# Interleaving the first two weight panels of a streaming-encoder step, on eight cores

## The chip, the cores and the metric

The kernel runs on the 8 cores of one Trainium2 chip. Every core runs the same program on its own share of the tokens; nothing is exchanged between cores. The metric is the device time in microseconds (us) of the slowest core; lower is better. A profile is taken from one execution, on its slowest core.

## The reference

One layer (DEPTH = 1) of a gated trunk with four token mixers, for 2048 prompt tokens and 64 sample tokens, D_MODEL = 1024, W_BR = 512:

```python
h = rmsnorm(x, g_pre[l])
proj = h @ w_in[l]
(a_u, a_v, a_z, b_a, b_b, b_z, c_x, c_z, d_b, d_c, d_x, d_z, gate_logits) = jnp.split(proj, SPLITS, axis=-1)
v_n = layernorm(a_v, ln_v_g[l], ln_v_b[l])
out_a = gmlp_spatial(a_u, v_n, w_s[l], b_s[l]) * jax.nn.silu(a_z)
glu = b_a * jax.nn.sigmoid(b_b)
...
merged = gates[:, :, 0] * (out_a @ w_branch[l, 0])
merged = merged + gates[:, :, 1] * (out_b @ w_branch[l, 1])
...
y = merged @ w_out[l]
x = x + rmsnorm(y, g_post[l])
```

## The kernel before, in words

Each core holds 324 columns of its own tokens (halo, 8 sample tokens, 256 prompt tokens; NB = 324) and 64 more sample tokens (the "chunk"). Channels lie on the 128 partitions, so x is eight k-tiles of 128 x 324. The weights come as 106 units of 128 x 1024, in the order of the list UNITS: the first eight are the panels BB and BA of the convolution branch, in turn; then four V units; then all others. A ring of SLOTS = 7 buffers holds them.

Each fp32 product is made of three matmuls on a high and a low part: high weight by high x, high weight by low x, low weight by high x. ScalarE rounds a weight to its high part (`high`, L480; in halves `high_half`, L485); VectorE subtracts it to get the low part (`low`, L625; `low_half`, L631). For the first eight units (u < EARLY) x is taken as it comes, times g_pre (`first_high`, L519; `first_low`, L753), and the row factor of the RMSNorm is multiplied in afterwards, on the accumulated result (`scale_first`, L660). One k-tile of a panel is three matmuls (L1061).

The row factor is made meanwhile. ScalarE squares x (`square`, L523), VectorE adds the squares up (`add_squares`, L757), TensorE sums them over partitions (`all_squares`, job "R", L1015), VectorE adds eps (L638), GpSimd takes the inverse root (L410), VectorE sets up a diagonal (L651), and TensorE spreads it to all partitions (`spread`, job "RB", L1024). Two constants say at which (unit, k-tile) TensorE issues these two jobs:

```python
R_AT, RB_AT = (2, 6), (3, 4)
```

When the spread factor is there, VectorE copies it (x_sum, L790), scales unit 0 (`scale_first(0)`), and then makes the normalised x for all later units: `xs` (L800), its low part `h_lo` (L806, L809), the chunk (L793, L795, L810), with the low parts of units 5, 6 and 7 in between. Behind that stand `scale_first(1)`, `low(8)`, and the walk through the units that makes the gates, the convolution taps, the layer norm of V and the pooled branch. Every engine's program is written out in order by hand; each engine runs its own in that order, with semaphores between them.

All loads are issued by SyncE in one order. Unit 0 and unit 1 (HALVED = 2) are loaded in halves, the x tiles in five pieces (X_PARTS). Six PSUM banks (RING) take the accumulators in turn, so unit 6 needs the bank of unit 0 and unit 7 the bank of unit 1, free once `scale_first` has read them.

TensorE begins with 13 dummy products on constants (`keep_clock`, L1115; each is two matmul instructions in the trace) and has more of them at the places in FILL.

Of the kernel before, what the change touches and what calls it, by code (L numbers as in the profile page):

```python
# [23 lines left out]
ALU = mybir.AluOpType  # L24
# [3 lines left out]
P = 128  # L28
# [45 lines left out]

R_AT, RB_AT = (2, 6), (3, 4)

# [85 lines left out]

HALVED = 2


# [21 lines left out]
def build(nc, x_t, xc_t, w_all, cols, bs_rows, lnv_rows, ws_t, pool_w, y_t, states_out, v_s):  # L187
# [97 lines left out]
    w_landed = [sem(f"w_landed{s}") for s in range(SLOTS)]  # L285
    half_landed = [sem(f"half_landed{n}") for n in range(2 * HALVED)]
    half_hi_done, half_lo_done = sem("half_hi_done"), sem("half_lo_done")
    w_hi_done, w_lo_done = sem("w_hi_done"), sem("w_lo_done")
# [65 lines left out]
    def _(sp):  # L354
# [5 lines left out]

        def load_half(u, half):
            n = slice(half * WB, (half + 1) * WB)
            sp.dma_start(w_raw[u][:, n], w_all[u, :, n]).then_inc(half_landed[2 * u + half], 16)

        def load_x(n):
            k = slice(*X_PARTS[n])
            sp.dma_start(xa[:, k, :], x_t[:, k, :]).then_inc(x_loaded[n], 16)

        load_x(0)
        load_half(0, 0)  # L370
        load_x(1)
        load_x(2)
        load_half(0, 1)
        load_x(3)
        load_x(4)
        for half in range(2):
            load_half(1, half)
        load(HALVED)
# [94 lines left out]
    def _(act):  # L473
        def high(u):

            s = u % SLOTS
            act.wait_ge(w_landed[s], 16 * (u // SLOTS + (s >= HALVED)))
            if u >= SLOTS:
                act.wait_ge(acc_done, UNIT_DONE[u - SLOTS])
            act.activation(w_hi[s][:, :], w_raw[s][:, :], ACT.Copy).then_inc(w_hi_done, 1)  # L480

        def high_half(u, half):
            act.wait_ge(half_landed[2 * u + half], 16)
            n = slice(half * WB, (half + 1) * WB)
            act.activation(w_hi[u][:, n], w_raw[u][:, n], ACT.Copy).then_inc(half_hi_done, 1)  # L485

# [30 lines left out]
        def first_high(k):  # L517
            act.wait_ge(x_loaded[X_PART[k]], 16)
            act.activation(xg_hi[:, k, :], x[:, k, :], ACT.Copy, scale=xa[:, k, 0:1]).then_inc(xg_hi_done, 1)  # L519
# [7 lines left out]
        first_high(0)  # L527
        high_half(0, 0)
        for k in range(1, CT):
            first_high(k)  # L530
        high_half(0, 1)
        for k in range(CT, KT):
            first_high(k)
        high_half(1, 0)
        high_half(1, 1)
        square(0)
        high(2)
        square(1)
        act.wait_ge(x_chunk_loaded, 16)
        act.activation(x_sq[:, :, NB:NH], xc[:, :, :], ACT.Square).then_inc(squared, 1)  # L540
        for u in range(3, READY):
            high(u)
# [77 lines left out]
    def _(dve):  # L620
# [5 lines left out]

        def low_half(u, half):

            dve.wait_ge(half_hi_done, 2 * u + half + 1)
            n = slice(half * WB, (half + 1) * WB)  # L630
            dve.tensor_tensor(w_lo[u][:, n], w_raw[u][:, n], f(w_hi[u])[:, n], ALU.subtract).then_inc(half_lo_done, 1)  # L631

# [127 lines left out]
        first_low(0)  # L760
        low_half(0, 0)
        for k in range(1, CT):
            first_low(k)
        low_half(0, 1)
        for k in range(CT, KT):
            first_low(k)
        low_half(1, 0)
        low_half(1, 1)
        dve.wait_ge(squared, 1)
        add_squares(0, 2, 2, own)  # L770
        low(2)
        dve.wait_ge(squared, 2)
# [18 lines left out]
        dve.drain()  # L791
        scale_first(0)
        dve.tensor_tensor(xs[:, :, chunk], xc[:, :, :], xa[:, :, 0:1].to_broadcast([P, KT, DEC]), ALU.mult)  # L793
        dve.drain()
# [18 lines left out]
        for u, (name, ph, i) in enumerate(UNITS):  # L813
# [29 lines left out]
            if name not in ("G", "BR") and u >= EARLY:  # L843
                dve.wait_ge(acc_done, DONE[key])
            if 0 < u < EARLY:
                scale_first(u)
# [142 lines left out]
    def _(pe):  # L989
# [127 lines left out]
        LATE = 6  # L1117
        FILL = {(0, 4): 3, (0, 6): 3, (1, 0): 2, (1, 4): 1}
        pe.wait_ge(consts_set, 1)
        keep_clock(13)  # L1120
        for u, (name, ph, i) in enumerate(UNITS):
            s = u % SLOTS
# [11 lines left out]
            if u >= HALVED and u != AT["O", 0, 1]:  # L1134
                pe.wait_ge(w_lo_done, u - HALVED + 1)
            if name == "V":
                values(i, s)
# [26 lines left out]
            elif u < EARLY:  # L1164
                def before(k):
                    keep_clock(FILL.get((u, k), 0))
                    if u < HALVED and k % CT == 0:
                        pe.wait_ge(half_lo_done, 2 * u + k // CT + 1)
                    if u == 0:
                        pe.wait_ge(xg_ready, k + 1)  # L1170
                    if (u, k) == R_AT:
                        all_squares()
                    if (u, k) == RB_AT:
                        spread("RB", "R", NH)

# [104 lines left out]
```

## Time and profile before

| what | value |
|---|---|
| median of 3 runs | 354.41 us (353.89 to 356.8) |
| profiled execution, its own time | 354.19 us |
| its span on the slowest core (core 5) | 352.0 us |
| spans of all cores | 350.3 to 352.0 us |
| TensorE busy | 335.1 us (95%) |
| VectorE busy | 276.9 us (79%) |
| ScalarE busy | 209.2 us (59%) |
| HBM read and write over the span | 168 GB/s |

The profiled execution's own time is 2.19 us longer than its span. Busy shares are means over the whole span; which engine holds up the others has to be read stretch by stretch.

### The profile page before, as it was taken

Reading aid. Unit: us, or ns where it says so; the run is one execution under the profiler, and the core shown is the slowest. Engines: PE = TensorE matmul, PEld = TensorE weight load, DVE = VectorE, ACT = ScalarE, POOL = GpSimd, SP = SyncE. Lnnn points to the kernel's source line nnn. Section 1 sums busy time; section 2 is a strip of 40 time slices with the busy share of each in tenths; the row PEclk is TensorE's granted clock in tenths of the full one; section 3 lists DMA queues with packets and bytes.
Section 4 is the critical chain, followed back from the end, with each engine's and each line's share of the span. In section 5 each row is a group of like instructions: output and inputs, shape, how many; then the busy total and the mean of one; then the engine's idle time right before and its main releaser. Section 6 shows DMA issues by size and latency. Waiting matters only on the chain.

```text
span 352.0 us, 6747 instructions; the slowest of 8 cores (350.3 to 352.0 us)
## 1 busy us (share of the span) xinstructions
PE 335.1 (95%) x2586; PEld 328.8 (93%) x2586; DVE 276.9 (79%) x415; ACT 209.2 (59%) x359; POOL 50.8 (14%) x57
## 2 busy tenths in 40 slices
PE   7999899999889999999999999999999999999970
PEld 6899788999889999999999999999999999999970
DVE  2768989998888787779888998999967667886534
ACT  3864278336534788885677688888645576564210
POOL 0011331114333000000000200000000003254003
PEclk9899999999999999999999999999999999999996
DMA  6999533554434465555555565555555555553003
GB/s 158 328 309 257 162 119 122 179 181 155 144 120 142 159 196 180 182 181 179 181 179 182 181 201 183 179 180 182 182 175 181 182 179 180 179 180 120 2 0 123
DMA packets 18207, 59.66 MB, mean 169 GB/s; under 512 B 1984, under 2 KB 3392, under 8 KB 18176
## 3 DMA queue, kind: packets, MB, share of 16 engines
q1 hardware_dynamic: 18176, 59.24, 52.3%
q8 instruction: 20, 0.33, 0.4%
q14 instruction: 11, 0.09, 0.1%
HBM read 57.83 MB, written 1.40 MB: 168 GB/s over the span
## 4 chain that ended last, share of the span: by engine, by line
PE 74%; DVE 13%; DVEq 6%; issue 2%; DMA 2%; POOL 1%; ACTq 0%; SPq 0%; ACT 0%
PE acc L1061 71%; DVE w_lo L625 4%; DMA xa<-in_x_t 2%; DVEq L690 1%; DVEq L661 1%; DVE xs L800 1%; DVEq L708 1%; DVE win L689 1%; DVEq L719 1%; PE pair L1115 1%; DVE scaled L660 1%; DVE v_n L839 1%; PE acc L1042 1%; ACTq L574 0%; DVE h_lo L806 0%
## 5 line engine op out<-in xcount | busy, mean ns | idle before, releaser
L1061 PE MATMUL acc<-h_hi,w_hi 128*128 128x264 f32 (+2 forms) x544 | 155.8, 286 | 1.0 <-DVEq L708 1.0
L1061 PE MATMUL acc<-h_hi,w_lo 128*128 128x264 f32 (+2 forms) x544 | 155.3, 285 | 0.0
L1061 PE MATMUL acc<-h_lo,w_hi 128*128 128x264 f32 (+2 forms) x544 | 155.1, 285 | 0.0
L625 DVE TENSOR_TENSOR w_lo<-w_raw,w_hi 128x1024 fp32r<-128x1024 f32 x102 | 127.9, 1262 | 10.5 <-issue 1.8
L480 ACT ACTIVATE w_hi<-w_raw 128x1024 fp32r<-128x1024 f32 x102 | 107.2, 1054 | 28.7 <-DMA w_raw<-in_w_all 24.4
L1061 PEld LDWEIGHTS acc<-h_hi,w_hi 128*128 128x128 f32 x544 | 102.3, 188 | 1.2 <-DVE w_lo L625 1.2
L1061 PEld LDWEIGHTS acc<-h_lo,w_hi 128*128 128x128 f32 x544 | 102.4, 188 | 0.1
L1061 PEld LDWEIGHTS acc<-h_hi,w_lo 128*128 128x128 f32 x544 | 102.3, 188 | 0.0
L514 ACT ACTIVATE tap<-glu,col 128x256 f32<-128x256 f32 x120 | 51.0, 497 | 2.7 <-DVEq L860 1.6
L718 DVE TENSOR_TENSOR pair<-pair,tap 128x1024 f32<-128x1024 f32 x29 | 35.6, 1226 | 3.7 <-ACT tap L514 2.6
L1061 PE MATMUL acc<-out_hi,w_hi 128*128 128x264 f32 x128 | 36.4, 284 | 0.0
L1061 PE MATMUL acc<-out_hi,w_lo 128*128 128x264 f32 x128 | 36.3, 284 | 0.0
L1061 PE MATMUL acc<-out_lo,w_hi 128*128 128x264 f32 x128 | 36.2, 283 | 0.0
L424 POOL TENSOR_TENSOR out_lo<-res,out_hi 128x264 fp32r<-128x264 f32 x16 | 17.3, 1079 | 118.9 <-ACT out_hi L502 118.9
L1061 PE MATMUL acc<-xg_hi,w_hi 128*128 128x324 f32 x64 | 21.6, 338 | 3.1 <-DVEq L661 1.7
L1061 PEld LDWEIGHTS acc<-out_lo,w_hi 128*128 128x128 f32 x128 | 24.0, 188 | 0.0
L1061 PEld LDWEIGHTS acc<-out_hi,w_hi 128*128 128x128 f32 x128 | 24.0, 188 | 0.0
L1061 PEld LDWEIGHTS acc<-out_hi,w_lo 128*128 128x128 f32 x128 | 24.0, 188 | 0.0
L1061 PE MATMUL acc<-xg_hi,w_lo 128*128 128x324 f32 x64 | 20.3, 317 | 0.0
L1061 PE MATMUL acc<-xg_lo,w_hi 128*128 128x324 f32 x64 | 20.3, 317 | 0.0
L491 ACT ACTIVATE sig<-acc,col 128x264 f32<-128x264 f32 x24 | 11.3, 471 | 14.3 <-PE acc L1061 14.3
L410 POOL TENSOR_TENSOR r_col<-r_in,nhalf 88x3 f32<-88x3 f32 (+1 forms) x3 | 2.7, 906 | 114.2 <-DVEq L645 92.8
(157 smaller groups left out, 411.2 us busy)
## 6 DMA issues: line engine op xcount, KB each, us to landing
w_raw<-in_w_all SPq DMA_DIRECT2D x102, 512.0 KB, 3.3
w_raw<-in_w_all SPq DMA_DIRECT2D x4, 256.0 KB, 8.0
xa<-in_x_t SPq DMA_DIRECT2D x3, 325.0 KB, 7.4
out_y_t<-xa SPq DMA_DIRECT2D x3, 264.0 KB, 2.7
lnv<-in_lnv_rows SPq DMA_DIRECT2D x1, 512.0 KB, 8.8
col<-in_cols SPq DMA_DIRECT2D x1, 370.0 KB, 11.4
xa<-in_x_t SPq DMA_DIRECT2D x2, 162.5 KB, 4.5
bsx<-in_bs_rows SPq DMA_DIRECT2D x1, 272.0 KB, 6.4
```

The lines of the kernel that those rows point to most:

```text
L424: pool.tensor_tensor(lo[:, c, :], src, f(hi)[:, c, :], ALU.subtract).then_inc(res_lo_done, 1)
L480: act.activation(w_hi[s][:, :], w_raw[s][:, :], ACT.Copy).then_inc(w_hi_done, 1)
L491: return act.activation(sig[:, SIG[key] % SIGS, 0:n], src, ACT.Sigmoid, bias=bias)
L514: ins = act.activation(tap[:, t % 2, c, :], glu[:, c, at:at + PT], ACT.Copy, scale=c1("conv_w", c * CK + t))
L625: dve.tensor_tensor(w_lo[s][:, :], w_raw[s][:, :], f(w_hi[s]), ALU.subtract).then_inc(w_lo_done, 1)
L660: dve.tensor_tensor(scaled[:, u % SCALED, :], bank(UNITS[u], NB), x_sum[:, 0:NB], ALU.mult).then_inc(scaled_ready, 1)
L661: dve.drain().then_inc(free(UNITS[u]), 1)
L689: dve.tensor_tensor(dst[:, 2 * d - 1:CL], src[:, 2 * d - 1:CL], src[:, d - 1:CL - d], ALU.add)
L690: dve.drain()
L708: dve.drain().then_inc(free(job), 1)
L718: dve.tensor_tensor(dst, conv_ps, tap[:, t % 2, :, :], ALU.add).then_inc(tap_used, 1)
L1061: ins = pe.matmul(bank(key, n), wt[s][:, wk], part[:, k, c0:c0 + n], start=(k == 0 and m == 0), stop=(k == nk - 1 and m == 2))
```

## The change

The first two units are computed together: two k-tiles of unit 0, the same two k-tiles of unit 1, and so on. Their weights come in six pieces (W_PIECES: unit, first and last k-tile), which lie between the pieces of x in SyncE's order, and ScalarE and VectorE split them in that order. On both of these engines unit 2 now stands ahead of the squares, and on ScalarE unit 3 ahead of the chunk's squares. `scale_first(1)` stands directly behind `scale_first(0)`. The dummy products are fewer (5 instead of 9 behind the first 13), and the two jobs of the row factor stand six k-tiles later in TensorE's program. The diff, cut to its core, has in this order the constants, the loads on SyncE, and the programs of ScalarE, VectorE and TensorE:

```diff
-R_AT, RB_AT = (2, 6), (3, 4)
+R_AT, RB_AT = (3, 4), (4, 2)
...
 HALVED = 2
+W_PIECES = [(0, 0, 4), (1, 0, 4), (0, 4, 6), (1, 4, 6), (0, 6, 8), (1, 6, 8)]
...
+        def load_piece(n):
+            u, a, b = W_PIECES[n]
+            sp.dma_start(w_raw[u][:, a * P:b * P], w_all[u, :, a * P:b * P]).then_inc(piece_landed[n], 16)
...
         load_x(0)
-        load_half(0, 0)
+        load_piece(0)
         load_x(1)
+        load_piece(1)
         load_x(2)
-        load_half(0, 1)
+        load_piece(2)
         load_x(3)
+        load_piece(3)
+        load_piece(4)
         load_x(4)
-        for half in range(2):
-            load_half(1, half)
+        load_piece(5)
         load(HALVED)
...
         first_high(0)
-        high_half(0, 0)
-        for k in range(1, CT):
-            first_high(k)
-        high_half(0, 1)
-        for k in range(CT, KT):
-            first_high(k)
-        high_half(1, 0)
-        high_half(1, 1)
+        high_piece(0)
+        first_high(1)
+        high_piece(1)
+        first_high(2)
+        first_high(3)
+        high_piece(2)
+        first_high(4)
+        first_high(5)
+        high_piece(3)
+        high_piece(4)
+        first_high(6)
+        first_high(7)
+        high_piece(5)
+        high(2)
         square(0)
-        high(2)
         square(1)
+        high(3)
         act.wait_ge(x_chunk_loaded, 16)
         act.activation(x_sq[:, :, NB:NH], xc[:, :, :], ACT.Square).then_inc(squared, 1)
-        for u in range(3, READY):
+        for u in range(4, READY):
             high(u)
...
         first_low(0)
-        low_half(0, 0)
-        for k in range(1, CT):
-            first_low(k)
-        low_half(0, 1)
-        for k in range(CT, KT):
-            first_low(k)
-        low_half(1, 0)
-        low_half(1, 1)
+        low_piece(0)
+        first_low(1)
+        low_piece(1)
...
+        first_low(6)
+        first_low(7)
+        low_piece(5)
+        low(2)
         dve.wait_ge(squared, 1)
         add_squares(0, 2, 2, own)
-        low(2)
         dve.wait_ge(squared, 2)
         add_squares(4, 6, 2, own)
...
         scale_first(0)
+        scale_first(1)
...
-            if 0 < u < EARLY:
+            if 1 < u < EARLY:
                 scale_first(u)
             if u == 1:
                 low(READY - 1)
...
-        FILL = {(0, 4): 3, (0, 6): 3, (1, 0): 2, (1, 4): 1}
+        FILL = {2: 2, 4: 2, 6: 1}
         pe.wait_ge(consts_set, 1)
         keep_clock(13)
+        for k in range(0, KT, 2):
+            keep_clock(FILL.get(k, 0))
+            for u in range(HALVED):
+                def before(kk):
+                    pe.wait_ge(piece_lo_done, 1 + max(n for n, (v, a, b) in enumerate(W_PIECES) if v == u and a <= kk < b))
+                    pe.wait_ge(xg_ready, kk + 1)
+
+                panel(UNITS[u], u, 0, KT, xg_hi, xg_lo, 0, NB, before, range(k, k + 2))
...
+            if u < HALVED:
+                continue
...
                 def before(k):
-                    keep_clock(FILL.get((u, k), 0))
-                    if u < HALVED and k % CT == 0:
-                        pe.wait_ge(half_lo_done, 2 * u + k // CT + 1)
-                    if u == 0:
-                        pe.wait_ge(xg_ready, k + 1)
                     if (u, k) == R_AT:
                         all_squares()
```

TensorE's program around the row factor's first job ("R", the eight small matmuls on x_sq). The number behind w_hi is the ring buffer, 69 being unit 0, so 71 is unit 2 and 72 unit 3. Before:

```order
L1061 MATMUL acc<-xg_hi,w_hi_71 128x324
L1061 MATMUL acc<-xg_lo,w_hi_71 128x324
L1061 MATMUL acc<-xg_hi,w_lo_64 128x324
L1015 MATMUL pair<-ones_dm,x_sq 97x1 x8
L1061 MATMUL acc<-xg_hi,w_hi_71 128x324
L1061 MATMUL acc<-xg_lo,w_hi_71 128x324
```

After:

```order
L1077 MATMUL acc<-xg_hi,w_hi_72 128x324
L1077 MATMUL acc<-xg_lo,w_hi_72 128x324
L1077 MATMUL acc<-xg_hi,w_lo_65 128x324
L1031 MATMUL pair<-ones_dm,x_sq 97x1 x8
L1077 MATMUL acc<-xg_hi,w_hi_72 128x324
L1077 MATMUL acc<-xg_lo,w_hi_72 128x324
```

The job stood behind six k-tiles of unit 2 and stands behind all eight of unit 2 and four of unit 3.

VectorE's program from the last pieces of units 0 and 1 to the first steps that use the spread factor (w_lo_62 is unit 0). Before:

```order
L631 TENSOR_TENSOR w_lo_63<-w_raw_56,w_hi_70 128x512 x2
L757 TENSOR_TENSOR x_sq<-x_sq 128x2x324
L625 TENSOR_TENSOR w_lo_64<-w_raw_57,w_hi_71 128x1024
L757 TENSOR_TENSOR x_sq<-x_sq 128x2x324 x2
L625 TENSOR_TENSOR w_lo_65<-w_raw_58,w_hi_72 128x1024
L757 TENSOR_TENSOR x_sq<-x_sq 128x4x64
L757 TENSOR_TENSOR x_sq<-x_sq 128x2x64
L625 TENSOR_TENSOR w_lo_66<-w_raw_59,w_hi_73 128x1024
L638 TENSOR_SCALAR r_in<-pair 97x4
L651 TENSOR_TENSOR diag<-col,r_col 97x388
L790 COPY x_sum<-pair 128x324
L660 TENSOR_TENSOR scaled<-acc,x_sum 128x324
```

After:

```order
L641 TENSOR_TENSOR w_lo_63<-w_raw_56,w_hi_70 128x256
L634 TENSOR_TENSOR w_lo_64<-w_raw_57,w_hi_71 128x1024
L767 TENSOR_TENSOR x_sq<-x_sq 128x2x324 x3
L634 TENSOR_TENSOR w_lo_65<-w_raw_58,w_hi_72 128x1024
L767 TENSOR_TENSOR x_sq<-x_sq 128x4x64
L767 TENSOR_TENSOR x_sq<-x_sq 128x2x64
L634 TENSOR_TENSOR w_lo_66<-w_raw_59,w_hi_73 128x1024
L648 TENSOR_SCALAR r_in<-pair 97x4
L661 TENSOR_TENSOR diag<-col,r_col 97x388
L805 COPY x_sum<-pair 128x324
L670 TENSOR_TENSOR scaled<-acc,x_sum 128x324 x2
```

Unit 2's low part stands ahead of all three additions of squares, and two panels are scaled behind the copy.

TensorE's program at the end of the first four k-tiles. Before:

```order
L1061 MATMUL acc<-xg_hi,w_hi_69 128x324
L1061 MATMUL acc<-xg_lo,w_hi_69 128x324
L1061 MATMUL acc<-xg_hi,w_lo_62 128x324
L1115 MATMUL pair<-ones 128x128 x3
L1061 MATMUL acc<-xg_hi,w_hi_69 128x324
```

After:

```order
L1077 MATMUL acc<-xg_hi,w_hi_70 128x324
L1077 MATMUL acc<-xg_lo,w_hi_70 128x324
L1077 MATMUL acc<-xg_hi,w_lo_63 128x324
L1131 MATMUL pair<-ones 128x128 x2
L1077 MATMUL acc<-xg_hi,w_hi_69 128x324
```

The first four were k = 0 to 3 of unit 0 with three dummy products behind them, and are k = 0 and 1 of units 0 and 1 with two.

## Rows read from the trace of the kernel before

**Rows 1.** The page: busy time, share of the span and instructions of each engine.

```profile
PE 335.1 (95%) x2586; PEld 328.8 (93%) x2586; DVE 276.9 (79%) x415; ACT 209.2 (59%) x359; POOL 50.8 (14%) x57
```

**Rows 2.** Span and mean granted clock, two of eight cores.

```profile
core 5: 352.0 us, clock 0.985
...
core 7: 350.4 us, clock 0.987
```

**Rows 3.** Chain that ended last, core 5: start us, us, what.

```profile
10.14 1.65 PE acc L1061 x6
11.79 1.28 PE pair L1115 x6
...
14.45 0.67 PE pair L1115 x6
...
16.00 0.44 PE pair L1115 x4
...
18.21 0.22 PE pair L1115 x2
...
27.66 0.50 DVE x_sum L790
...
98.53 0.44 DVE t_left L881
...
99.01 0.38 PE acc L1040 x2
```

**Rows 4.** VectorE's timeline, core 7: start us, us, what, [idle before <- releaser].

```profile
25.57 0.49 DVE L790 COPY x_sum<-pair 128x324 f32<-128x324 f32 x1 [1.47 <-PE pair L1024]
...
96.48 0.43 DVE L881 TENSOR_TENSOR t_left<-t_left,acc 128x264 f32<-128x264 f32 x1
```

**Rows 5.** TensorE's timeline, core 5.

```profile
20.04 0.31 PE L1061 MATMUL acc<-xg_hi,w_hi 128*128 128x324 f32 x1
...
22.72 1.45 PE L1015 MATMUL pair<-ones_dm,x_sq 128*97 128x1 f32 x16
...
26.80 0.82 PE L1024 MATMUL pair<-diag,ones 97*128 97x388 f32 x2
...
41.83 0.39 PE L1061 MATMUL acc<-xg_hi,w_hi 128*128 128x324 f32 x1 [1.66 <-DVEq L661]
```

**Rows 6.** By stretch, core 5: stretch, length, PE busy (x), granted clock, DMA share, GB/s.

```profile
10.50:12.00 1.50, 1.50 (x8) 0.54 1.07 297
...
42.00:46.00 4.00, 4.00 (x27) 1.00 0.21 79
```

**Rows 7.** The first of these stretches on core 7.

```profile
10.50:12.00 1.50, 1.50 (x13) 1.00 1.02 373
```

**Rows 8.** ScalarE's timeline, core 5.

```profile
7.73 0.57 ACT L519 ACTIVATE xg_hi<-xa 128x324 fp32r<-128x324 f32 x1 [0.67 <-DMA xa<-in_x_t]
8.93 1.02 ACT L519 ACTIVATE xg_hi<-xa 128x324 fp32r<-128x324 f32 x2 [0.64 <-DMA xa<-in_x_t]
...
14.48 1.27 ACT L523 ACTIVATE x_sq<-xa 128x1296 f32<-128x1296 f32 x1
15.66 1.04 ACT L480 ACTIVATE w_hi<-w_raw 128x1024 fp32r<-128x1024 f32 x1
```

**Rows 9.** VectorE's timeline, core 5.

```profile
17.91 1.75 DVE L757 TENSOR_TENSOR x_sq<-x_sq 128x648 f32<-128x648 f32 x2
...
30.44 1.23 DVE L625 TENSOR_TENSOR w_lo<-w_raw,w_hi 128x1024 fp32r<-128x1024 f32 x1
...
41.16 0.48 DVE L660 TENSOR_TENSOR scaled<-acc,x_sum 128x324 f32<-128x324 f32 x1
...
64.13 0.68 DVE L824 TENSOR_TENSOR acc<-acc,v_low 64x512 f32<-64x512 f32 x1
```

**Rows 10.** SyncE's timeline, core 5: the issue of unit 2's load.

```profile
5.67 0.62 SPq L359 DMA_DIRECT2D w_raw<-in_w_all  x1
```

**Rows 11.** DMA issues, same load: KB each, median us from issue to landing.

```profile
w_raw<-in_w_all SPq DMA_DIRECT2D x1, 512.0 KB, 9.6
```

More of the change, by code:

```diff
@@ L285, in build @@
     w_landed = [sem(f"w_landed{s}") for s in range(SLOTS)]
-    half_landed = [sem(f"half_landed{n}") for n in range(2 * HALVED)]
-    half_hi_done, half_lo_done = sem("half_hi_done"), sem("half_lo_done")
+    piece_landed = [sem(f"piece_landed{n}") for n in range(len(W_PIECES))]
+    piece_hi_done, piece_lo_done = sem("piece_hi_done"), sem("piece_lo_done")
     w_hi_done, w_lo_done = sem("w_hi_done"), sem("w_lo_done")
@@ L359, in load @@
             sp.dma_start(w_raw[u % SLOTS][:, :], w_all[u, :, :]).then_inc(w_landed[u % SLOTS], 16)
-        def load_half(u, half):
-            n = slice(half * WB, (half + 1) * WB)
-            sp.dma_start(w_raw[u][:, n], w_all[u, :, n]).then_inc(half_landed[2 * u + half], 16)
+        def load_piece(n):
+            u, a, b = W_PIECES[n]
+            sp.dma_start(w_raw[u][:, a * P:b * P], w_all[u, :, a * P:b * P]).then_inc(piece_landed[n], 16)
         def load_x(n):
@@ L480, in high, with high_piece @@
             act.activation(w_hi[s][:, :], w_raw[s][:, :], ACT.Copy).then_inc(w_hi_done, 1)
[L482 to L485, printed above, removed]
+        def high_piece(n):
+            u, a, b = W_PIECES[n]
+            act.wait_ge(piece_landed[n], 16)
+            act.activation(w_hi[u][:, a * P:b * P], w_raw[u][:, a * P:b * P], ACT.Copy).then_inc(piece_hi_done, 1)
         def sigmoid(key, src, n, bias=0.0):
@@ L625, in low, with low_piece @@
             dve.tensor_tensor(w_lo[s][:, :], w_raw[s][:, :], f(w_hi[s]), ALU.subtract).then_inc(w_lo_done, 1)
[L627 to L631, printed above, removed]
+        def low_piece(n):
+            u, a, b = W_PIECES[n]
+            c = slice(a * P, b * P)
+            dve.wait_ge(piece_hi_done, n + 1)
+            dve.tensor_tensor(w_lo[u][:, c], w_raw[u][:, c], f(w_hi[u])[:, c], ALU.subtract).then_inc(piece_lo_done, 1)
         def add_eps(job, n):
@@ L760, in _ @@
         first_low(0)
-        low_half(0, 0)
-        for k in range(1, CT):
-            first_low(k)
-        low_half(0, 1)
-        for k in range(CT, KT):
-            first_low(k)
-        low_half(1, 0)
-        low_half(1, 1)
+        low_piece(0)
+        first_low(1)
+        low_piece(1)
+        first_low(2)
+        first_low(3)
+        low_piece(2)
+        first_low(4)
+        first_low(5)
+        low_piece(3)
+        low_piece(4)
+        first_low(6)
+        first_low(7)
+        low_piece(5)
+        low(2)
         dve.wait_ge(squared, 1)
         add_squares(0, 2, 2, own)
-        low(2)
         dve.wait_ge(squared, 2)
```

## The prediction

> **What bounds the kernel now.** The page's first line [rows 1] says TensorE: 95% busy, its weight loads 93%. That is a mean over the span, so I read the chain that ended last, in order of time, on core 5, the slowest [rows 2]. It has three stretches. From 10.14 it is TensorE without a pause, through units 0, 1 and 2 and half of 3, up to the matmul that spreads the row factor, begun at 26.80 [rows 5]. At 27.66 it passes to VectorE, with the copy of that factor. It comes back to TensorE only at 99.01, behind the `t_left` product that VectorE began at 98.53 [rows 3]. From there it is mostly TensorE to the end.
>
> The middle stretch is the one to understand, since the change's largest visible effect (the wait of 1.66 us at 41.83 for the bank of unit 1 [rows 5]) lies inside it, on an engine that does not end it. A second core tests that reading. On core 7 the copy starts at 25.57 and `t_left` at 96.48 [rows 4]: 70.91 us. On core 5 it is 27.66 to 98.53 [rows 3]: 70.87 us. So one core is 2.09 us ahead at the copy, still 2.05 us ahead at the end of the stretch, and its span is 1.6 us shorter (350.4 against 352.0 [rows 2]). VectorE needs 70.9 us from the copy whatever the rest does, and when the copy starts sets the end.
>
> Why is core 5 late at the copy? Its clock was granted at 0.54 from 10.5 to 12 [rows 6], nearly the lower of the two levels (1.2 of 2.4 GHz); on core 7 it was 1.00 there [rows 7]. On core 5 six dummy matmuls took 1.28 us in that stretch and 0.67 us behind it, and two k-tiles of a panel 1.65 us [rows 3], where six k-tiles take 22.72 - 20.04 = 2.68 us later [rows 5], 0.447 us each.
>
> **The change part by part.** The question is only when the copy of the row factor starts. It stands behind the spread on TensorE, the spread six k-tiles behind the squares, and the squares at a fixed place in the program.
>
> *Where interleaving starts to differ.* Up to k = 1 of unit 0 nothing moves. x's second piece is landed at 7.73 [rows 8]. Then came x's third piece, 325 KB, used from 8.93 [rows 8]; now a weight piece of 256 KB stands in that place, so it lands no later. Its high part takes about half of 1.04 us [rows 8], its low part about half of 1.23 us [rows 9], so TensorE has k = 0 of unit 1 at about 10.1 at the latest (8.93 + 0.5 + 0.6); I take 10.1. Before, TensorE began k = 2 of unit 0 at 10.14 [rows 3]. In either kernel 14 k-tiles of the two units are then left, so the interleaving by itself starts nothing earlier.
>
> *Those 14 k-tiles.* Before, TensorE ran through them without a wait until unit 2 at 20.04 [rows 3, 5]. After, it should not wait either: all bytes of x and of both units together are the same as before, and they were landed and split on ScalarE when it began the squares at 14.48 [rows 8]; add two subtractions on VectorE and the last weights are there at about 15.3. TensorE gets to the last two pairs at about 17 to 18 (worked out below). The two extra issues on SyncE and the smaller pieces are covered by that margin; if it were gone, each us would count in full. What does shrink is the dummy work: 18 matmuls before, 1.28 + 0.67 + 0.44 + 0.22 = 2.61 us [rows 3]; after, ten: four in the slow stretch at 1.28 / 6, six at 0.67 / 6, so 0.85 + 0.67 = 1.52. That gives back 1.09 us (0.5 if the slow stretch catches all ten, 1.5 if none). Unit 2 starts at 20.04 - 1.09 = 18.95.
>
> *Unit 2's own weights.* Its load was issued at 5.67 and landed 9.6 later, 15.27 [rows 10, 11], with the same bytes ahead of it as now. High part 1.04, low part 1.23, as it now stands ahead of the squares: 17.6. Hidden behind TensorE at 18.95. The price is paid by the squares: ScalarE does them at 16.3 to 18.7 (two of 1.2 each [rows 8]) and not from 14.48. Then VectorE adds (three of 0.87 us [rows 9]), takes unit 3's low part (about 21.7) and adds the chunk's: ready at 22.6. Unit 3 starts at 18.95 + 3.57 = 22.5, so this is hidden, with less than a us to spare.
>
> *The row factor's two jobs.* Before, six k-tiles of unit 2 lay between 20.04 and the squares at 22.72 [rows 5]: 2.68 us. After, there are twelve: 18.95 + 5.36 = 24.31. That is 2.68 - 1.09 = 1.59 us later. From the squares to the spread there were six k-tiles (two of unit 2, four of unit 3), 22.72 to 26.80 [rows 5], and there are six again (four of unit 3, two of unit 4), so the spread is at 28.39 and the copy starts at 29.25, also 1.59 us later.
>
> *The second panel scaled early.* It is taken from 41.16, where it took 0.48 [rows 9] plus a drain, and put 13 us earlier in the same stretch on VectorE. Nothing is removed, so 70.9 us stay 70.9. The wait of 1.66 us on TensorE [rows 5] goes, but another comes: unit 5's low part, done at 30.44 + 1.23 = 31.67 [rows 9], moves by 1.59 and by the 0.6 of the scaling put ahead, to 33.9. TensorE asks for it at about 31.4 (28.39, six k-tiles, and some 0.3 for the spread itself), so it waits 2.5 us at unit 5. Unit 8 starts about when it did, behind unit 8's low part, which keeps its place behind the copy. TensorE is not the engine that ends this stretch, so that costs nothing.
>
> **Sum.** + 2.68 (squares six k-tiles later) - 1.09 (fewer dummies) + 0 (all else) = + 1.59 us on the core that decides. The profiled execution took 354.19, of which 352.0 is the span, and the median is 354.41, so within 0.2 of it. 354.19 + 1.59 = 355.8.
>
> **The rivals.**
>
> *The clock stays up on every core.* The low stretch hit core 5 and not core 7, so it is not certain to hit the slowest one. At full clock the 14 k-tiles take 14 x 0.447 = 6.3 us and the dummies 1.1: unit 2 could start at 17.5, its weights allow 17.6, and unit 3 waits for its low part to 21.7. The squares are then at 21.7 + 1.79 = 23.5, and all is 0.75 us later than on core 5 before: 354.9. What speaks for my forecast is that the opening up to 10.1, after which the level fell, is left as thin as it was.
>
> *TensorE is the bound after all: faster.* If TensorE's gaps counted, the 1.09 and the 1.66 us would both be saved: 354.19 - 2.75 = 351.4. For it speaks the 95%; against it, that the stretch of 70.9 us was equal on two cores that were 2 us apart at its start, and that TensorE would then have used its lead. The Trainium skill, page "Perfetto Trace Analysis", section "Identifying the Most-Contended Engine", says to improve the engine with the highest occupancy, for TensorE by the share of its weight loads. By that rule this rival holds; the chain of this trace disagrees for the 71 us in which the change acts.
>
> *The new wait lowers the clock: slower.* 2.5 us without work at unit 5 could bring the low level back; of such a stretch before [rows 3, 5] one sees 0.61 us lost on six dummies and 0.76 on two k-tiles, and I take 1.9 for a whole one, so 354.19 + 1.59 + 1.9 = 357.7. It counts only if TensorE then ends V later than VectorE first reads V, at 64.13 [rows 9] before. V's four units, from about 45.4, are some 15 us (estimate: 64 matmuls of 512 columns, at 0.149 us for 324), so there are over 3 us to lose before it decides. The 1.66 us wait at 41.83 was followed by a clock of 1.00 [rows 6]. The Trainium skill, page "TensorE: Matmul & The Clock Gate", section "HAM oscillation — how this bites in real kernels", says that a TensorE kept waiting for data is throttled and starts its next work cold; at 1.66 us the trace does not show it, and of a wait of 2.5 us there is no row.
>
> *The interleaving does not hold up.* If the smaller pieces came over 2 us later than their bytes say, TensorE would wait at k = 6 and the copy would go back with it: at 1 us beyond the margin, 356.8.
>
> **How the numbers follow.** Forecast 0.62; full clock 0.22; TensorE bound 0.05; low clock again 0.04; late pieces 0.04; the rest, 0.03, is scatter. Time: 355.8. Bounds of the forecast: dummies give back 0.5 to 1.5 and the 14 k-tiles start up to 0.1 either way, 1.1 to 2.3 us. The runs lie up to 0.4 either side. The full-clock case less that scatter is 354.5, the forecast's upper bound with it 356.9; so 354.5 to 356.9. A measurement of this kernel tells 1%, 3.5 us, from no change: faster would be below 350.9, slower above 357.9. Every case lies inside, the low clock just so: faster 0.02, same 0.94, slower 0.04.
>
> **What would show it.** In the changed kernel's profile: unit 2 on TensorE at 18.5 to 19.3 on a core with a low stretch; squares at about 24.3, spread at 28.4, copy at 29.2; 70.9 us from there to `t_left`, about 100.1; no wait at unit 7 and one of about 2.5 us at unit 5. It would be wrong if the copy came at 27.7 or earlier, if the 70.9 us shrank with the earlier scaling, or if the end stayed while the copy moved.

## The result, and the profile after

The changed kernel takes 358.51 us (median of four runs, 357.31 to 360.05) against 354.15 us of the kernel before on the same chip: a ratio of 1.0114, 95% interval 1.0081 to 1.0146. By the medians it is slower by 4.4 us, where 1.6 was forecast. In some executions of most of these kernels cores of one die or of both are held at a lower clock, in the two traces that show it for some 158 us from about 100 us on; those executions are left out of every ratio here.

Span and clock of the slowest core in the changed kernel, as in [rows 2]:

```profile
core 1: 356.6 us, clock 0.977
```

The other seven have 352.4 to 355.2 us. VectorE's timeline on core 1, from the splitting of unit 2 to the `t_left` product, answers to [rows 4] and [rows 9] (start us, us, instruction, idle before and what ended it):

```profile
19.03 1.23 DVE L634 TENSOR_TENSOR w_lo<-w_raw,w_hi 128x1024 fp32r<-128x1024 f32 x1 [2.51 <-ACT w_hi L483]
...
24.18 0.79 DVE L767 TENSOR_TENSOR x_sq<-x_sq 128x256 f32<-128x256 f32 x2
...
31.11 0.49 DVE L805 COPY x_sum<-pair 128x324 f32<-128x324 f32 x1 [1.45 <-PE pair L1040]
31.68 1.13 DVE L670 TENSOR_TENSOR scaled<-acc,x_sum 128x324 f32<-128x324 f32 x2
...
101.59 0.43 DVE L897 TENSOR_TENSOR t_left<-t_left,acc 128x264 f32<-128x264 f32 x1
```

The copy of the row factor starts at 31.11, where the forecast was 29.25 and [rows 3] had 27.66. From there to `t_left` it is 70.48 us, against 70.87 in [rows 3]. On the eight cores that stretch is 70.47 to 70.50 us, though the copy starts anywhere from 28.21 (core 0) to 31.45 (core 3). So the reading of the bound holds: the copy sets when the middle of the program ends.

The profiled execution took 358.54, of which 356.6 is the span. Against the one before it is 4.35 longer: the copy + 3.45 (31.11 - 27.66), the stretch to `t_left` - 0.39, the rest of the program + 1.54 (356.6 - 101.59 against 352.0 - 98.53), the time outside the span - 0.25. The third term is not of the change. TensorE's timeline on core 1, late in the program:

```profile
307.43 0.39 PE L1077 MATMUL acc<-out_hi,w_hi 128*128 128x264 f32 x1 [1.04 <-POOL out_lo L427]
```

and the chain behind that wait (start us, us, what):

```profile
299.47 4.96 DMA w_raw<-in_w_all
...
304.45 1.06 ACT w_hi L483
...
305.90 1.48 POOL out_lo L427
...
307.43 12.64 PE acc L1077 x102
```

A weight that landed late held up ScalarE, GpSimd and TensorE for a us. On the other seven cores the rest takes 253.2 to 254.2. A rest of 255.0 and more also turns up on single cores of kernels that keep the old order of loads (below: 255.1 on core 0 with the two jobs alone, 256.0 on core 2 with the dense halves), so it is taken as scatter that fell on the core with a late copy. Only this execution left a trace; that the other three are made up in the same way is not shown.

What the change did is the copy's 3.45, less the 0.39. TensorE on core 1, as in [rows 5]:

```profile
20.31 0.41 PE L1077 MATMUL acc<-xg_hi,w_hi 128*128 128x324 f32 x1 [1.06 <-DVE w_lo L634]
...
24.32 0.42 PE L1077 MATMUL acc<-xg_hi,w_hi 128*128 128x324 f32 x1 [0.19 <-DVE w_lo L634]
...
26.18 0.59 PE L1031 MATMUL pair<-ones_dm,x_sq 128*97 128x1 f32 x6
...
30.25 0.82 PE L1040 MATMUL pair<-diag,ones 97*128 97x388 f32 x2
...
35.81 0.41 PE L1077 MATMUL acc<-xg_hi,w_hi 128*128 128x324 f32 x1 [2.06 <-DVE w_lo L634]
```

Unit 2 starts at 20.31, not 18.95, after a wait of 1.06 for its low part; unit 3 waits another 0.19. From the squares (26.18) to the copy it is 4.93, as it was (27.66 - 22.72 = 4.94). No wait is left at unit 7, and 2.06 us stand at unit 5.

Why unit 2's weights are late is read on two engines. SyncE on core 1, which answers to [rows 10]:

```profile
3.05 0.43 SPq L364 DMA_DIRECT2D w_raw<-in_w_all  x1
3.52 1.93 SPq L368 DMA_DIRECT2D xa<-in_x_t  x1
...
7.89 0.69 SPq L360 DMA_DIRECT2D w_raw<-in_w_all  x1
```

ScalarE on core 1, as in [rows 8]:

```profile
6.46 0.63 ACT L488 ACTIVATE w_hi<-w_raw 128x512 fp32r<-128x512 f32 x1 [2.43 <-DMA w_raw<-in_w_all]
...
17.94 1.06 ACT L483 ACTIVATE w_hi<-w_raw 128x1024 fp32r<-128x1024 f32 x1 [2.04 <-DMA w_raw<-in_w_all]
18.91 2.44 ACT L526 ACTIVATE x_sq<-xa 128x1296 f32<-128x1296 f32 x2
```

SyncE's seventh issue, x's fourth piece, took 1.93 us in place of some 0.43, and unit 2's load went out at 7.89, where [rows 10] has 5.67. It landed at 17.9 instead of 15.27, and the squares stand behind it: 18.91 instead of 14.48 [rows 8]. VectorE's sums are done at 24.97 (24.18 + 0.79), where 22.6 was forecast. Cores 3, 5 and 7 show the same (issues of 1.8 us, unit 2 landed at 17.5 to 17.9). On the other four no issue takes over 1.2 us, and unit 2 lands at 15.0 to 17.2.

On cores 3 and 5 a second thing comes on top. By stretch, core 5: stretch, length, busy time of PE, PEld, DVE, ACT and POOL (instructions), granted clock, DMA share, GB/s:

```profile
10.50:12.00 1.50, 1.48 (x5) 1.49 (x6) 1.19 (x3) 1.32 (x4) 0.00 (x0) 0.50 1.06 354
12.00:14.00 2.00, 2.00 (x10) 2.00 (x10) 1.85 (x5) 1.35 (x4) 0.00 (x0) 0.50 0.87 196
14.00:16.50 2.50, 2.50 (x11) 2.50 (x11) 0.75 (x3) 1.33 (x3) 0.00 (x0) 0.50 0.89 312
```

The clock is at the lower level (0.50, 1.2 of 2.4 GHz) up to 16.50. In the kernel before, the third of these stretches on the same core was at the higher:

```profile
14.00:16.50 2.50, 2.50 (x21) 2.50 (x21) 2.02 (x3) 2.50 (x3) 0.00 (x0) 1.00 0.96 349
```

Eleven matmuls in place of 21, then. So on core 5 TensorE comes to unit 2 at 20.78 (core 3: 21.13) by itself and waits for no weight.

### The profile page after: what moved, and what is told of

It reads as the page before. It is cut to its first block, busy times and chain, and to the rows that moved or that the text cites. A ratio compares the mean times of both kernels' runs of the same rounds, so it can differ in the third digit from the quotient of the medians.

```text
span 356.6 us, 6751 instructions; the slowest of 8 cores (352.4 to 356.6 us)
## 1 busy us (share of the span) xinstructions
PE 336.3 (94%) x2578; PEld 329.0 (92%) x2578; DVE 277.0 (78%) x417; ACT 209.5 (59%) x361; POOL 49.0 (14%) x57
## 2 busy tenths in 40 slices
DMA packets 18495, 59.66 MB, mean 167 GB/s; under 512 B 2016, under 2 KB 3936, under 8 KB 18464
## 4 chain that ended last, share of the span: by engine, by line
PE 68%; DVE 13%; DVEq 6%; DMA 4%; issue 2%; SPq 2%; ACT 1%; POOL 1%; ACTq 1%
PE acc L1077 66%; DVE w_lo L634 5%; DMA w_raw<-in_w_all 4%; DVEq L700 1%; SPq L368 1%; DVE xs L816 1%; DVEq L718 1%; DVE win L699 1%; SPq L364 1%; DVEq L729 1%; DVEq L671 1%; DVE scaled L670 1%; ACT x_sq L526 1%; DVE v_n L855 1%; ACT w_hi L483 1%
## 5 line engine op out<-in xcount | busy, mean ns | idle before, releaser
L634 DVE TENSOR_TENSOR w_lo<-w_raw,w_hi 128x1024 fp32r<-128x1024 f32 x102 | 127.8, 1260 | 14.7 <-ACT w_hi L483 6.9
L427 POOL TENSOR_TENSOR out_lo<-res,out_hi 128x264 fp32r<-128x264 f32 x16 | 15.5, 969 | 122.9 <-ACT out_hi L505 122.9
L1077 PE MATMUL acc<-xg_hi,w_hi 128*128 128x324 f32 x64 | 22.4, 350 | 5.4 <-DVE w_lo L634 3.3
L1077 PE MATMUL acc<-xg_hi,w_lo 128*128 128x324 f32 x64 | 21.1, 329 | 0.0
L1077 PEld LDWEIGHTS acc<-xg_hi,w_hi 128*128 128x128 f32 x64 | 12.9, 202 | 7.2 <-DVE w_lo L634 4.1
## 6 DMA issues: line engine op xcount, KB each, us to landing
w_raw<-in_w_all SPq DMA_DIRECT2D x2, 256.0 KB, 6.2
```

The costliest lines, as they stand in the source:

```text
L427: pool.tensor_tensor(lo[:, c, :], src, f(hi)[:, c, :], ALU.subtract).then_inc(res_lo_done, 1)
L634: dve.tensor_tensor(w_lo[s][:, :], w_raw[s][:, :], f(w_hi[s]), ALU.subtract).then_inc(w_lo_done, 1)
L1077: ins = pe.matmul(bank(key, n), wt[s][:, wk], part[:, k, c0:c0 + n], start=(k == 0 and m == 0), stop=(k == nk - 1 and m == 2))
```

## The experiments

All ratios are to the kernel before, run beside each kernel on its chip.

**The two jobs alone.** The kernel before, with only the places of the jobs changed:

```diff
-R_AT, RB_AT = (2, 6), (3, 4)
+R_AT, RB_AT = (3, 4), (4, 2)
```

> The kernel before with one edit: the row factor's two jobs six k-tiles later, at (3, 4) and (4, 2). Theory A (their place sets the start of the copy, and the copy sets the end): the squares 2.68 us later than in the kernel before, the copy too, 70.9 us from the copy to t_left as before, time 354.15 + 2.7 = 356.8, ratio 1.0076. Theory B (the changed kernel is slow because its loads land late, and the place of the jobs costs nothing): ratio 1.000 within 0.002.

1.0058, interval 1.0039 to 1.0078. The latest copy of the kernel before is on core 1:

```profile
27.67 0.50 DVE L790 COPY x_sum<-pair 128x324 f32<-128x324 f32 x1 [1.47 <-PE pair L1024]
```

The latest of this kernel is on core 1 too:

```profile
30.34 0.49 DVE L790 COPY x_sum<-pair 128x324 f32<-128x324 f32 x1 [1.48 <-PE pair L1024]
...
101.25 0.43 DVE L881 TENSOR_TENSOR t_left<-t_left,acc 128x264 f32<-128x264 f32 x1
```

It is 2.67 us later, and 70.91 us follow it. That 2.67 agrees with 2.68 so closely is luck, since core by core the copies are 0.6 to 3.3 us later. But from unit 2's start to the squares this kernel takes 5.39 us on core 1 (20.02 to 25.41), 2.7 more than before, and from there to the copy 4.93 as before. The term + 2.68 of the sum is confirmed.

**The jobs put back in the changed kernel.**

```diff
-R_AT, RB_AT = (3, 4), (4, 2)
+R_AT, RB_AT = (2, 6), (3, 4)
```

> The changed kernel with the two jobs back at (2, 6) and (3, 4). Theory A: the squares then wait only for the sums, which on the slow cores of the changed kernel were ready about 1.2 us before the squares began, so the copy starts some 1.2 us earlier there, time 358.5 - 1.2 = 357.3, ratio to the kernel before 1.009. Theory B: no change against the changed kernel, ratio 1.012. If the place were the whole loss, the ratio would be 1.004 or less.

1.0104, interval 1.0074 to 1.0135: nothing is won. On core 2, TensorE's two jobs:

```profile
25.03 2.73 PE L1031 MATMUL pair<-ones_dm,x_sq 128*97 128x1 f32 x16 [1.84 <-DVEq L796]
32.33 0.82 PE L1040 MATMUL pair<-diag,ones 97*128 97x388 f32 x2
```

Three stretches around them:

```profile
19.00:22.00 3.00, 2.84 (x20) 2.58 (x18) 2.65 (x3) 3.00 (x3) 0.00 (x0) 1.00 1.03 349
22.00:24.50 2.50, 1.19 (x9) 0.92 (x7) 2.42 (x4) 0.79 (x2) 0.00 (x0) 1.00 1.01 328
25.20:32.00 6.80, 6.80 (x32) 6.80 (x33) 1.95 (x3) 4.64 (x5) 1.02 (x1) 0.50 0.95 327
```

The squares now wait 1.84 us for their sums, which came no earlier, and after the wait TensorE is at the lower level for 6.8 us. The six k-tiles between the two jobs run at half speed, so the copy is at 33.18, 8.15 us behind the squares instead of 4.93. On seven of the eight cores the copy is 6.5 to 8.2 us behind the squares. So the later place of the jobs is not what costs the changed kernel: with sums that are ready at up to 25 us it could not run the squares much earlier. The Trainium skill, page "TensorE: Matmul & The Clock Gate", section "HAM oscillation — how this bites in real kernels", says that a TensorE kept waiting for data starts its next work cold, in an example with waits of 3 to 5 us for DMA; here the trace agrees, 1.00 ahead of the wait and 0.50 after it, with a wait of 1.84 us. Not every wait does it: with dense pieces (below) TensorE waits 1.57 us for unit 2 on core 7, and the clock stays up until 34.3, behind the wait at unit 5.

**Unit 1's weights ahead of the last x.** The kernel before, with the old halves in the new kind of order:

```diff
         load_x(1)
+        load_half(1, 0)
...
         load_x(3)
+        load_half(1, 1)
         load_x(4)
-        for half in range(2):
-            load_half(1, half)
```

> The kernel before with its nine loads of the opening in another order: the halves of unit 1 between the pieces of x (x0, unit 0 half 0, x1, unit 1 half 0, x2, unit 0 half 1, x3, unit 1 half 1, x4), same sizes, same count, compute order untouched. Theory B in its form that the order of the loads makes the queue stall: an issue on SyncE takes over 1.5 us on some cores as in the changed kernel (1.93 us at its seventh), unit 2 lands at 17 to 18 and not at 15.7 or earlier, copy 1 us or more later, ratio 1.003 or more. If the small pieces and the larger count (eleven for nine) make the stall: no issue over 0.9 us, unit 2 lands as before, ratio 1.000 to 1.003 (x lands later by 0.8 us, which TensorE sees in units 0 only).

1.0065, interval 1.0043 to 1.0088. Nothing but the order of nine loads differs, no piece is smaller, and TensorE's program is the old one. SyncE on core 3:

```profile
3.52 1.71 SPq L367 DMA_DIRECT2D xa<-in_x_t  x1
...
6.83 0.67 SPq L359 DMA_DIRECT2D w_raw<-in_w_all  x1
```

The same core by stretch:

```profile
10.50:12.00 1.50, 0.54 (x2) 0.54 (x3) 1.15 (x3) 1.50 (x4) 0.00 (x0) 0.50 1.05 403
12.00:17.00 5.00, 5.00 (x23) 5.00 (x21) 3.92 (x8) 4.19 (x8) 0.00 (x0) 0.50 1.03 325
```

The long issue is there, and the low stretch is on all eight cores, on three of them (3, 5, 6) 6.8 us long. Unit 2 starts at 20.8 to 22.6. Its weights, though, land at 14.3 to 15.5 on seven cores, as before. So the order makes the opening thin and brings the low clock, and the late landing of unit 2 needs something more.

**Four pieces instead of six.** The changed kernel, the last four pieces joined to two:

```diff
-W_PIECES = [(0, 0, 4), (1, 0, 4), (0, 4, 6), (1, 4, 6), (0, 6, 8), (1, 6, 8)]
+W_PIECES = [(0, 0, 4), (1, 0, 4), (0, 4, 8), (1, 4, 8)]
```

> The changed kernel with units 0 and 1 in four pieces of four k-tiles each, not six, in the same order among the pieces of x: nine loads, none of rows under 1.3 KB. Theory C (the small pieces and the larger count make unit 2 land late): unit 2 lands at 14.3 to 15.7 as it did with the same order of halves, and starts 1 to 2 us earlier on TensorE on the slow cores, copy of the slowest at about 30, ratio 1.007. Theory D (the order alone, unit 1 ahead of x, is to blame): no better than the changed kernel, ratio 1.011.

1.0079, interval 1.0065 to 1.0094. Unit 2's weights land at 14.7 to 15.9 on seven cores and 16.8 on core 7; the long issue stays (1.5 to 1.9 us on six cores), and so does the low stretch on cores 1, 4, 5 and 7. The two extra pieces set back unit 2's landing, not the opening. What they cost in time is not clear of the noise, since the interval overlaps that of the changed kernel.

**Pieces stored densely.** The changed kernel, its six pieces read from tensors of their own, in which the rows of a piece follow each other, instead of out of `w_all`, whose rows lie 4 KB apart:

```diff
-            sp.dma_start(w_raw[u][:, a * P:b * P], w_all[u, :, a * P:b * P]).then_inc(piece_landed[n], 16)
+            src = w_a[n, :, :] if n < 2 else w_b[n - 2, :, :]
+            sp.dma_start(w_raw[u][:, a * P:b * P], src).then_inc(piece_landed[n], 16)
```

> The changed kernel with its six pieces stored densely in memory (rows of one piece one behind the other) in place of rows with a pitch of 4 KB; nothing else changed. If the pitch made the early loads slow: 270 KB or more per us between 6 and 9 us where the changed kernel's slow cores had 180 to 240, unit 2 landed by 16, ratio 1.007 or less. If not: the same rates, ratio 1.011.

1.0047, interval 1.0032 to 1.0062. Core 7 has the latest copy. ScalarE there:

```profile
4.63 0.63 ACT L489 ACTIVATE w_hi<-w_raw 128x512 fp32r<-128x512 f32 x1 [0.45 <-DMA w_raw<-in_w_a]
...
16.03 1.06 ACT L484 ACTIVATE w_hi<-w_raw 128x1024 fp32r<-128x1024 f32 x1 [0.88 <-DMA w_raw<-in_w_all]
```

VectorE there:

```profile
29.25 0.50 DVE L806 COPY x_sum<-pair 128x324 f32<-128x324 f32 x1 [1.47 <-PE pair L1041]
```

The opening by stretch (the last column is GB/s):

```profile
5.00:9.00 4.00, 3.38 (x19) 3.12 (x19) 1.94 (x3) 1.61 (x4) 0.00 (x0) 1.00 0.90 242
10.50:12.00 1.50, 1.50 (x12) 1.48 (x11) 0.99 (x3) 1.28 (x3) 0.00 (x0) 1.00 0.95 307
```

The same two stretches of the changed kernel, core 7:

```profile
5.00:9.00 4.00, 2.69 (x14) 2.39 (x13) 0.69 (x1) 1.12 (x2) 0.00 (x0) 1.00 0.87 183
10.50:12.00 1.50, 0.98 (x4) 0.98 (x4) 1.44 (x4) 1.50 (x4) 0.00 (x0) 0.66 1.05 372
```

The same bytes in the same order come at 242 instead of 183 GB/s from 5 to 9 us, the first piece of unit 0 is split at 4.63 instead of 7.18 (core 7 of the changed kernel), no issue up to unit 2's load takes over 1.04 us on any core, and the clock stays up in the opening on all eight. Over the first 9 us, on core 7 of the kernel before, of the order alone, of the changed kernel and of this one:

```profile
0.00:9.00 9.00, 6.87 (x32) 6.34 (x32) 2.31 (x7) 3.91 (x7) 0.30 (x5) 1.00 0.71 185
0.00:9.00 9.00, 7.00 (x32) 6.60 (x32) 2.25 (x6) 3.25 (x5) 0.30 (x5) 1.00 0.72 147
0.00:9.00 9.00, 6.32 (x29) 6.03 (x29) 1.69 (x5) 3.17 (x5) 0.30 (x5) 1.00 0.66 128
0.00:9.00 9.00, 7.01 (x34) 6.75 (x35) 2.94 (x7) 4.03 (x7) 0.31 (x5) 1.00 0.72 177
```

On all cores the rates are 161 to 194 GB/s, 131 to 150, 128 to 154 and 173 to 187. So the order alone takes the rate down as far as the whole change does, and dense storage brings it back. Unit 2 lands at 15.0 to 16.0 and the copy starts at 28.17 to 29.25. This is the forecast's kernel: loads that are as fast as they were, and a copy at 29.25 and 1.0045 (355.8 / 354.19) as forecast. That the copy agrees so closely is partly luck: TensorE, at full clock, waits 1.57 us for unit 2's low part and starts it at 18.40, 0.55 ahead of the forecast; then it waits 0.16 at unit 3, and the squares stand 5.92 us behind unit 2's start (24.32) and not 5.36. So of the 1.0114, some 0.007 goes with dense storage, and 0.0047 is what the changed order of work costs, net of what it gains. Dense halves gain the kernel before 0.0025 as well (below), so not all of the 0.007 is a loss that the change brought.

Two rules of the Trainium skill bear on this. Page "Perfetto Trace Analysis", section "DMA Optimizations", says that transfers under 2 KB carry much overhead. The changed kernel has 544 more packets under 2 KB (3936, where it was 3392), and joining pieces won 0.0035, which is within the noise; the dense kernel has the same 3936 and wins 0.0067, so where the rows lie counted for more than their size. Page "DMA: Bandwidth & Descriptors", section "Latency and other measured facts", gives rates that fall, for copies between HBM tensors, with rows that lie larger powers of two apart (512 KiB to 8 MiB), and advises to pad that distance or to lay tiles out contiguously. Laying the pieces out contiguously helped here, for loads of rows 4 KB apart. Whether the mechanism is the same was not tried: the dense pieces also lie at other addresses, and no run pads the rows or moves the tensor alone.

**Another queue for the pieces.** The changed kernel, its six pieces issued by ScalarE:

```diff
-            sp.dma_start(w_raw[u][:, a * P:b * P], w_all[u, :, a * P:b * P]).then_inc(piece_landed[n], 16)
+            act.dma_start(w_raw[u][:, a * P:b * P], w_all[u, :, a * P:b * P]).then_inc(piece_landed[n], 16)
```

> The changed kernel with its six pieces issued by ScalarE at its start, SyncE issuing x and all from unit 2 on. If the issue that took 1.9 us on SyncE is the cause of the late loads: unit 2 issued at about 3 us and landed by 15.5, copy of the slowest at about 29.5, ratio 1.006. If the stalled issue is only the sign of transfers that are slow in themselves: unit 2 no earlier than 16.5 to 18, ratio 1.010 or more.

1.0106, interval 1.009 to 1.0122. SyncE on core 5:

```profile
0.74 2.94 SPq L364 DMA_DIRECT2D xa<-in_x_t  x5
3.72 1.18 SPq L360 DMA_DIRECT2D w_raw<-in_w_all  x1
```

ScalarE on core 5:

```profile
17.16 0.42 ACT L478 ACTIVATE w_hi<-w_raw 128x256 fp32r<-128x256 f32 x1 [1.56 <-DMA w_raw<-in_w_all]
17.48 1.05 ACT L473 ACTIVATE w_hi<-w_raw 128x1024 fp32r<-128x1024 f32 x1
```

Unit 2's load goes out at 3.72, where the changed kernel's core 5 had it at 8.22, and is split at 17.48, where it was 17.51: the last piece of unit 1 is at 17.16 now. Between 5 and 9 us this core moves 184 GB/s. With two queues unit 2's load passes the pieces, but it lands at 16.46 on this core, and unit 1's last piece at 17.14 (15.49 in the changed kernel). Long issues now turn up on both queues (1.6 to 1.9 us on cores 1, 2 and 6). So the long issue was a sign of transfers that were behind, not their cause.

**Squares in their old place.** The changed kernel with `square(0)` ahead of `high(2)`, `add_squares(0, ...)` ahead of `low(2)`, the chunk's squares ahead of `high(3)`, and the jobs at (2, 6) and (3, 4).

> The changed kernel with the squares back in their old order (the first half of them and its sum ahead of unit 2, unit 3 behind them) and the two jobs back at (2, 6) and (3, 4); loads as in the changed kernel. If the loss is the place of the jobs together with the late squares: sums ready 1 to 1.5 us earlier (about 23.5 on the slow cores), squares on TensorE at about 23.5 and not 26.2, no wait there of over 1 us, copy at about 28.5 to 29, ratio 1.004 to 1.005. If the late loads are the larger part: sums no earlier than 24.5, ratio 1.008 or more.

1.0036, interval 1.0013 to 1.0058. On core 3 the squares wait 0.61 us for their sums and are at 23.87; the clock falls at 26.8, and the copy is at 30.47. On core 1 they wait 0.62 at 24.02, the clock stays, and the copy is at 29.04. Having the squares behind unit 2 and the jobs late cost the changed kernel 0.0078 together; the transfers are as slow as there (unit 2 lands at 15.1 to 18.1).

**Dense pieces and squares in their old place.** Both of these edits in one kernel.

> The changed kernel with dense pieces, squares in the old order and the jobs back at (2, 6) and (3, 4): everything of the interleaving with the three suspected costs taken away. If these three are the whole loss: copy at 25 to 26, ratio 0.995 to 0.997, level with the dense halves without interleaving. If interleaving itself costs: above 1.000.

0.9992, interval 0.9971 to 1.0013. With both costs gone the interleaved kernel is as fast as the one before and no faster; the copy at 25 to 26 that was expected if nothing else cost time did not come. Four cores have copies at 26.7 to 27.6. On cores 2, 4, 6 and 7 the clock falls between 23 and 26 us after a wait of the squares for their sums, and their copies are at 28.0 to 29.5; the wait is 0.66 us on core 2, but 0.65 on cores 1 and 3, where the clock stays:

```profile
22.94 1.53 PE L1031 MATMUL pair<-ones_dm,x_sq 128*97 128x1 f32 x16 [0.66 <-DVEq L796]
```

**The second panel scaled early, alone.** The kernel before with

```diff
         scale_first(0)
+        scale_first(1)
...
-            if 0 < u < EARLY:
+            if 1 < u < EARLY:
```

> The kernel before with one edit: the second panel scaled right behind the first. Theory A: TensorE's wait of 1.66 us at unit 7 goes, units 5 to 8 wait 0.6 us more for their low parts, time the same within 0.2%, ratio 1.000. Rival (TensorE's waits count): 1.66 us less, ratio 0.995.

0.9971, interval 0.995 to 0.9992. Copy to `t_left`, slowest core:

```profile
26.57 0.50 DVE L790 COPY x_sum<-pair 128x324 f32<-128x324 f32 x1 [1.46 <-PE pair L1025]
...
97.08 0.43 DVE L882 TENSOR_TENSOR t_left<-t_left,acc 128x264 f32<-128x264 f32 x1
```

70.51 us, and 70.48 to 70.51 on all cores, against 70.87 to 70.92 before. The edit shortens the fixed stretch by 0.4. In the chain of the kernel before, core 5, the scaling of unit 1 was followed by a gap:

```profile
41.23 0.41 DVE scaled L660
41.64 0.55 issue
42.19 1.23 DVE w_lo L625
```

Behind unit 0 the same scaling costs 0.50 and two short gaps of 0.05 and 0.09: 0.64 added for 0.96 taken away. That is 0.32 of the 0.4. And 0.4 us is only 0.0011 of the time; the rest of the 0.0029 is not explained by the edit (the interval reaches to 0.9992, and in the traced execution no core had a low stretch in the opening, where three had one in the kernel before).

**Jobs earlier.** That kernel, with the jobs at (2, 5) and (3, 2) and unit 4's low part behind the squares' mean.

> The kernel before with the second panel scaled early, the two jobs earlier, at (2, 5) and (3, 2), and unit 4's low part moved behind the sum of eps, into the time of the inverse root. Theory A: on the slow cores one k-tile less ahead of the squares and one less between squares and spread, 0.9 us off the copy, and 0.4 us off the stretch behind it as with the early scaling alone: ratio 0.996 or a little less. If TensorE waits for the sums on the fast cores and the clock falls there, as with the jobs put back in the changed kernel: no better than 0.998.

0.9991, interval 0.9972 to 1.001. The copy is at 25.1 to 26.7, where the early scaling alone has 25.7 to 26.6. On core 5 a wait of 0.50 us for the sums was followed by a clock of 0.50 from 22.6 on, and its copy was at 26.74, the latest. Nothing was gained over the early scaling.

**Dense halves.** The kernel before, its four halves stored densely.

```diff
-            sp.dma_start(w_raw[u][:, n], w_all[u, :, n]).then_inc(half_landed[2 * u + half], 16)
+            sp.dma_start(w_raw[u][:, n], w_h[2 * u + half, :, :]).then_inc(half_landed[2 * u + half], 16)
```

> The kernel before with the four halves of units 0 and 1 stored densely in memory; nothing else changed. If the pitch slowed the early loads here too: unit 0's first half landed at about 4.2 us on every core (before: 4.0 to 6.9), x's last piece 1 us earlier, no low clock in the opening, copy of the slowest at about 26, ratio 0.995 to 0.996. If it is particular to the order of the changed kernel: ratio 1.000.

0.9975, interval 0.9952 to 0.9997. On core 5 the first half of unit 0 is split at 4.21, where the kernel before had it at 6.43; the clock stays up in the opening on all eight cores, and the copy is at 26.3 to 26.9 on seven of them (28.53 on core 0, where the clock fell at 24.6, again after the squares' wait for sums).

**Dense halves and early scaling.** Both in the kernel before.

> The kernel before with dense halves and the second panel scaled early. 0.4 us less in the stretch from the copy to t_left on top of the dense halves: ratio 0.994 to 0.995, and the fastest of the versions so far.

None of its executions counts for a ratio, so there is none. In the traced one, cores 0 to 3 have copies at 26.00 to 26.39, 70.48 to 70.49 us behind them and spans of 350.4 to 352.8. Whether the two gains add up stays open; the versions that beat both kernels here are the early scaling alone and the dense halves alone.

## Why the prediction was wrong, step by step

**The bound: right.** The copy of the row factor sets the end; 70.47 to 70.50 us follow it on every core, whatever the wait at unit 7 or unit 5.

**Interleaving starts nothing earlier: right, and 0.4 to 0.5 us optimistic.** Unit 1 begins at 10.52 on core 5 and 10.60 on core 1, where at the latest 10.1 was worked out. On core 5 its 256 KB landed at 9.08, later than the 325 KB that stood in that place before (8.91), and its splits took 0.63 and 0.69, not 0.5 and 0.6.

**The 14 k-tiles and unit 2's weights: this is the step that failed.** "With the same bytes ahead of it as now" was taken to mean the same landing, 15.27. The bytes were the same, but the transfers were slower: in the new order alone the rate up to 9 us fell as far (1.0065), the two extra pieces set back unit 2's landing, and with dense pieces the rate came back and unit 2 landed by 16.0 (1.0047). Unit 2 landed at 17.5 to 17.9 on four cores, and its split was no longer hidden behind TensorE: on core 1 TensorE waited 1.06 for it. On cores 3 and 5 the thin opening also kept the clock down for 6.8 us, where the forecast had a low stretch as long as before. By one way or the other unit 2 started at 20.2 to 21.1 on the four cores, 1.2 to 2.2 after the forecast, and the copy at 30.98 to 31.45, 1.7 to 2.2 after it. The dummies gave back what was forecast (up to the next matmul each, 2.22 us on core 5 before and 1.08 on core 1 now, so 1.14 for 1.09), but the wait for unit 2 took it away again.

**The row factor's jobs: right.** + 2.68 forecast, + 2.7 measured with that edit alone, and squares to copy stayed at 4.93.

**The early scaling: mechanism right, size off.** "70.9 stays 70.9" was wrong by 0.4 us in favour of the change: an idle gap behind the old place went with it. On core 1 the wait at unit 7 went (three other cores wait 0.4 there for a low part), and 2.06 us came at unit 5 (2.5 forecast).

**The rivals.** The clock that stays up on every core describes core 0: unit 2 at 17.37 and copy at 28.21, where 17.5 and 28.41 (27.66 + 0.75) were worked out. A low clock after the wait at unit 5 did come; on core 1:

```profile
37.00:39.00 2.00, 2.00 (x9) 2.00 (x8) 2.00 (x4) 1.12 (x3) 1.43 (x2) 0.50 0.00 0
```

It cost nothing at the end, since the stretch on VectorE is the same on cores with it (1, 3, 4, 5, 6) and without (0, 2, 7): that rival's margin held, and its price did not fall due. TensorE as the bound, which the Trainium skill's page "Perfetto Trace Analysis", section "Identifying the Most-Contended Engine", would suggest at 93% for its weight loads, is refuted: with the early scaling alone the wait of 1.66 us at unit 7 went, and the stretch to `t_left` shrank by 0.4 only, most of it VectorE's own gap. The rival of late pieces was nearest to what happened and was given 0.04. It looked at the last pieces of units 0 and 1, though, and these were not waited for late in the panels; it was the load queued behind them that was late.

**The size.** On core 1 the copy is 1.86 behind the forecast (31.11 - 29.25), the fixed stretch 0.39 shorter, the rest with its late weight 1.54 longer, the time outside the span 0.25 shorter: + 2.76, against 358.54 - 355.8 = 2.74. The first term is the failed step. The third is taken as scatter, which is on single cores of several kernels here; the 0.4 us allowed for it were too little.

## What to carry to other kernels

Before a load is moved, take its landing time as open even where all bytes ahead of it are the same: order, piece size and the way the rows lie in memory each changed it here, and dense storage gave back 0.0067 of the changed kernel's 1.0114. Where one engine's fixed stretch sets the end, cost an edit by when that stretch can start, and check it by comparing two cores. Moving a job earlier on TensorE gains nothing once TensorE has to wait there for its input: the jobs put back gave 1.0104 against 1.0114, the jobs earlier 0.9991 against 0.9971, and behind waits of 1.0 to 1.8 us for the sums the path to the copy was up to 3.2 us longer, at the lower clock.

## What the runs showed of the hardware that was not expected

In the kernels that read unit 0's first half out of `w_all`, rows of 2 KB that lie 4 KB apart, it was split anywhere from 3.9 to 7.6 us, and in those that had it stored densely from 3.9 to 5.1; the rate from 5 to 9 us went from 183 to 242 GB/s on the same core with the same bytes. A SyncE issue that takes 0.43 us took 1.8 to 1.9 on four cores of the changed kernel and 1.5 to 2.1 on all eight of the one with the squares in their old place. With dense pieces none took over 1.4, but in two other dense kernels one took 1.6 (with squares in their old place) and one 1.7 (dense halves and early scaling). The lower clock followed waits of TensorE as short as 0.50 us on one core (the jobs earlier) and did not follow ones of 0.62 and 0.65 us on others (core 1, squares in their old place; cores 1 and 3, dense and squares in their old place) nor one of 1.57 us (core 7, dense pieces). So the length of one wait does not settle it.
